# Attention scores of two heads at a time, from both halves of the array's rows, and two z blocks loaded into space that the inverse has left

**Trace summary.** How to read it: one execution, slowest core, us unless ns; L and a number is a source line. 1 busy time by engine, 2 the same in 40 slices (tenths; PEclk the granted TensorE clock), 3 DMA queues, 4 the chain that set the end, 5 groups by cost and what they waited for, 6 DMA issues and landing times.

```text
span 469.6 us, 7375 instructions; the slowest of 8 cores (455.7 to 469.6 us)
## 1 busy us (share of the span) xinstructions
PE 434.4 (92%) x2784; PEld 377.4 (80%) x2784; DVE 346.0 (74%) x508; ACT 292.0 (62%) x493; POOL 37.7 (8%) x46
## 2 busy tenths in 40 slices
PE   2999999999999879999999979998889899999982
PEld 2979999999988769999999746787667688888862
DVE  4966747865888961538659867856898899999785
ACT  5914776557142662735438865667678788687695
POOL 0001205310000691000000000000000000000000
PEclk9998999999999985999999987999999999999998
DMA  7825165541121231064622999669699999999901
GB/s 236 290 68 157 25 112 112 96 63 45 47 89 46 91 136 47 1 225 123 213 91 73 292 347 344 243 210 282 225 279 354 342 334 315 337 335 330 314 7 45
DMA packets 27428, 85.97 MB, mean 183 GB/s; under 512 B 2656, under 2 KB 7040, under 8 KB 27392
## 3 DMA queue, kind: packets, MB, share of 16 engines
q1 hardware_dynamic: 21312, 76.43, 49.4%
q0 software_dynamic: 4736, 4.19, 5.7%
q10 hardware_dynamic: 1344, 4.87, 3.7%
HBM read 84.94 MB, written 0.54 MB: 182 GB/s over the span
## 4 chain that ended last, share of the span: by engine, by line
PE 56%; DVE 21%; ACT 9%; DMA 5%; issue 4%; DVEq 4%; ACTq 1%; SPq 0%
PE acc L1752 12%; PE acc L1556 8%; PE pair_b L1752 6%; DVE kvb L1200 5%; PE one L1593 4%; DMA raw<-blocks 4%; DVE w L641 3%; PE pair_a L1556 3%; PE acc L1542 3%; PE pair_a L1609 2%; DVE Y L1334 2%; DVE solved L1331 2%; ACT gcb L933 2%; PE acc L1550 2%; ACT L809 2%
## 5 line engine op out<-in xcount | busy, mean ns | idle before, releaser
L637 ACT ACTIVATE w<-raw 128x1024 fp32r<-128x1024 f32 x62 | 63.4, 1054 | 25.8 <-DMA raw<-blocks 22.1
L641 DVE TENSOR_TENSOR w<-raw,w 128x1024 fp32r<-128x1024 f32 x62 | 74.0, 1221 | 6.2 <-ACT w L637 6.1
L641 DVE TENSOR_TENSOR wl<-raw,wl 128x1024 fp32r<-128x1024 f32 x54 | 63.4, 1218 | 4.4 <-ACT wl L637 4.3
L1556 PE MATMUL acc<-h_new,w 128*128 128x320 f32 x328 | 58.6, 332 | 0.0
L1556 PEld LDWEIGHTS acc<-h_new,w 128*128 128x128 f32 x328 | 53.6, 205 | 0.1
L637 ACT ACTIVATE wl<-raw 128x1024 fp32r<-128x1024 f32 x54 | 53.3, 1053 | 0.1
L1752 PE MATMUL acc<-wl,hT 128*128 128x512 f32 x192 | 46.8, 393 | 1.3 <-DVE wl L641 1.2
L1752 PEld LDWEIGHTS acc<-wl,hT 128*128 128x128 f32 x192 | 35.5, 188 | 10.1 <-issue 1.8
L1200 DVE SCALAR_TENSOR_TENSOR kvb<-convin,params,kvb 128x1024 f32<-128x1024 f32 x24 | 31.1, 1294 | 3.3 <-ACT kvb L885 1.5
L1556 PE MATMUL pair_a<-h_new,w 128*128 128x320 f32 x184 | 29.3, 309 | 0.0
L809 ACT ACT_TABLE_LOAD x17 | 21.8, 1283 | 9.9 <-DVE kvb L1200 8.3
(11 more groups left out here) (306 smaller groups left out, 859.5 us busy)
## 6 DMA issues: line engine op xcount, KB each, us to landing
raw<-blocks SPq DMA_DIRECT2D x136, 512.0 KB, 11.8
x_sb<-x_t SPq DMA_DIRECT2D x8, 512.0 KB, 10.2
bias<-bias ACTq DMA_DIRECT2D x4, 640.0 KB, 7.4
gcb<-consts POOLq DMA_DIRECT2D x4, 512.0 KB, 5.2
gcb<-gc_rows POOLq DMA_DIRECT2D x4, 512.0 KB, 11.9
gain<-gains ACTq DMA_DIRECT2D x3, 512.0 KB, 9.2
x_res<-x_own ACTq DMA_DIRECT2D x1, 512.0 KB, 6.8
out<-out_sb SPq DMA_DIRECT2D x2, 256.0 KB, 2.2
```

What stands on the lines that cost most here:

```text
L637: nc.scalar.activation(w_part(n, 0), raw_block(n), ACT.Copy).then_inc(hi_made, 1)
L641: nc.vector.tensor_tensor(w_part(n, 1), raw_block(n), w_part(n, 0).bitcast(f32), ALU.subtract).then_inc(lo_made, 1)
L1556: last = mm(bank_of(j)[:, :job.width], w_part(n, a)[:, part * P:(part + 1) * P], h, start=(first and a + b == 0), stop=(end and a == 1))
```

**Starting point.**

| | us |
|---|---|
| median of 3 runs | 472.43 (471.36 to 472.45) |
| the profiled execution, its own time | 471.43 |
| its span on the slowest core (core 6) | 469.6 |
| the fastest core's span (core 2) | 455.7 |
| TensorE busy on core 6 | 434.4 (92%) |
| VectorE busy | 346.0 (74%) |
| ScalarE busy | 292.0 (62%) |

**Task.**

```python
h = rmsnorm(x, g_mix);  proj = h @ w_in        # q,k,v of A | q,k,v of B (before conv) | z | beta, decay | gates a, b
# mixer A, 8 heads of 64: each chunk of 64 tokens sees its own chunk and the 8 before it
scores = (q * 64**-0.5) @ k.T + rel_bias[h, clip(distance)]     # masked outside the band
y_a = softmax(scores) @ v
# mixer B, 4 heads of 128: conv(4)+silu on q, k, v, then a gated delta rule over chunks
o_b = rmsnorm(gated_delta_rule(l2norm(q_b), l2norm(k_b), v_b, g, beta)) * silu(z)
merged = sigmoid(gate_a) * (y_a @ w_branch_a) + sigmoid(gate_b) * (o_b @ w_branch_b)
x = x + merged @ w_out          # then a SwiGLU feed-forward, a per-layer embedding, a last rmsnorm
```

**Modification.** Four things are altered.

1. `scores` now takes a pair of heads. Both heads' 640 keys are multiplied in products of 128 columns that alternate between the lower and the upper half of the array's rows: even tile 0, odd tile 1, even 1, odd 2, even 2, odd 3, even 3, odd 4, even 4, and, after a wait until the last even one is done (`even_ready`), odd 0. The two results stand in three neighbouring banks of `four_banks` (`pair_a` and `one2` made one tensor): even at columns 0 to 640, odd at 896 to 1536, so that only the last even and the first odd product share a bank. A pair is issued in every second slot (`u` = 1, 3, 5), the first one ahead of the slots as before, now also behind `o_made`. The products with the values have one bank left (`one[1]`), and each waits until the one before it is read (`ya_made`).
2. Blocks 24 and 25 (half of z) get two places of their own (`ONCE_AT`), at 114 and 118 KB, the old space of the levels, from the last `tt_final` on. The nine wide places then take 26 to 34. The tile `cq` moves away from there, at the price of a drain ahead of its copies. The stage `kq` on ScalarE waits for the low part of block 25 before it writes `oq` into the same space.
3. The bias loads of heads 4 to 7, until now both issued by ScalarE at step 63, move to steps 64 and 66.
4. ScalarE takes the SiLU of a q column (`conv_q`) one step later, and VectorE makes the low part of block 51 behind that of `yT` rather than ahead of it.

```diff
-RAW_SLOT = [n % EARLY_RAW if n < N_WIDE else (n - N_WIDE + EARLY_RAW) % RAW for n in range(MORE_AT[0])]
-_in_turn = [(MORE_AT[0] - N_WIDE + EARLY_RAW + s) % RAW for s in range(RAW)]
-for _n in range(MORE_AT[0], N_BLOCKS):
+ONCE_AT = (N_WIDE, N_WIDE + 1)
+ONCE = RAW + len(MORE_AT)
+RAW_SLOT = [n % EARLY_RAW for n in range(N_WIDE)] + [ONCE + s for s in range(len(ONCE_AT))]
+_in_turn = [(EARLY_RAW + s) % RAW for s in range(RAW)]
+for _n in range(N_WIDE + len(ONCE_AT), N_BLOCKS):
...
-    for n, step in enumerate((c0 + 10, c0 + 16, last + 2, last + 2)):
+    for n, step in enumerate((c0 + 10, c0 + 16, last + 3, ATTENTION0 - 1)):
         put(step, "bias", n)
...
+                elif n in ONCE_AT:
+                    sp.wait_ge(tt_final, ROUNDS)
...
                     if name == "kq":
                         act.wait_ge(kq_ready, 1)
                         log_exp()
+                        lo_wait(act, ONCE_AT[-1])
...
-                for j in ended_before(step - 1) if step else ():
+                for j in ended_before(step - 2) if step > 1 else ():
                     if JOBS[j].kind == "conv_q":
                         silu(JOBS[j].feature)
...
-                dve.wait_ge(sc_ready, h + 1)
+                dve.wait_ge(sc_ready, h // 2 + 1)
...
-                STT(sc[h % 2][:, :], pair_a[:, 0:WINDOW], A_DIM ** -0.5, bias[:, h, :], ALU.mult, ALU.add
+                STT(sc[h % 2][:, :], four_banks[:, SCORES_AT[h % 2]:SCORES_AT[h % 2] + WINDOW], A_DIM ** -0.5, bias[:, h, :], ALU.mult, ALU.add
...
-            ahead.to(FIRST_LATE - 1)
+            ahead.to(FIRST_LATE - 2)
             dve.wait_ge(yT_hi, 2)
...
-            def scores(h):
-                if h == 0:
+            def scores(p):
+                def tile(odd, n):
+
+                    rows = UPPER if odd else LOWER
+                    begin = SCORES_AT[odd] + n * P
+                    return mm(four_banks[:, begin:begin + P], qa[rows, p, :], ka[rows, p, tile_of(n)], start=True, stop=True)
+
+                if p == 0:
                     emptied(pe, last_query)
                     pe.wait_ge(tt_final, ROUNDS)
+                    pe.wait_ge(o_made, 1)
                 else:
-                    pe.wait_ge(sc_read, h)
-                rows = slice(A_DIM * (h % 2), A_DIM * (h % 2 + 1))
-                for a, e in ((0, BANK), (BANK, WINDOW)):
-                    last = mm(pair_a[:, a:e], qa[rows, h // 2, :], ka[rows, h // 2, a:e], start=True, stop=True)
-                last.then_inc(sc_ready, 1)
+                    pe.wait_ge(sc_read, 2 * p)
+                for n in range(BANK // P):
+                    tile(0, n)
+                    tile(1, n + 1)
+                tile(0, BANK // P).then_inc(even_ready, 1)
+                pe.wait_ge(even_ready, p + 1)
+                tile(1, 0).then_inc(sc_ready, 1)
...
-                if u + 1 < A_HEADS:
-                    scores(u + 1)
+                if u % 2 and u + 1 < A_HEADS:
+                    scores((u + 1) // 2)
...
-                    if v >= 2:
-                        pe.wait_ge(ya_made, v - 1)
+                    if v >= 1:
+                        pe.wait_ge(ya_made, v)
```

More of the change, by code:

```diff
@@ L379 @@
     SILU_ORDER += [n for name, n in STAGES[_step] if name == "silu"]
-    SILU_ORDER += [JOBS[j].feature for j in (ENDED[_step - 2] if _step > 1 else ()) if JOBS[j].kind == "conv_q"]
+    SILU_ORDER += [JOBS[j].feature for j in (ENDED[_step - 3] if _step > 2 else ()) if JOBS[j].kind == "conv_q"]
 SILUS_OF_V = max(SILU_ORDER.index(f) for f in range(B_HEADS)) + 1
@@ L410, in freed @@
             return next(s for s in range(len(PIECES)) if weights_by(s - 1) >= n - EARLY_RAW)
-        t = n - N_WIDE - 1
+        if n in ONCE_AT:
+            return LEVELS0 + 9
+        t = raw_slot(n) - EARLY_RAW - 1
         return LEVELS0 + 8 if t < 0 else RECURSION0 + 3 * t + (0 if t else 2)
-    first = N_WIDE + WIDE_RAW
+    first = N_WIDE + WIDE_RAW + len(ONCE_AT)
     return sorted(range(EARLY_RAW, first), key=lambda n: (freed(n), n)) + list(range(first, N_BLOCKS))
@@ L452, in hybrid_block @@
         convin = [at(f"convin{n}", [P, PAD + S], f32, 96 * K + 4128 * n) for n in range(2)]
-        cq = at("cq", [P, Q_COLS], f32, 121 * K)
+        cq = at("cq", [P, Q_COLS], f32, 100.5 * K)
         va_tok = at("va_tok", [P, 5, PAIRS * P], f32, 104 * K)
@@ L529, in hybrid_block @@
         raw += [at(f"raw{EARLY_RAW + s}", [P, 1024], f32, (60 + 4 * s if s else 203) * K) for s in range(WIDE_RAW)]
-        raw += [at(f"raw{RAW + s}", [P, 1024], f32, o * K) for s, o in enumerate((128, 132, 136, 8, 12, 124))]
+        raw += [at(f"raw{RAW + s}", [P, 1024], f32, o * K) for s, o in enumerate((128, 132, 136, 8, 12, 124, 114, 118))]
         w_early = [[at(f"w{s}_{n}", [P, 1024], f32r, (179 + 8 * s + 4 * n) * K) for n in range(2)] for s in range(EARLY_W)]
@@ L565, in hybrid_block @@
         acc2 = ctx.enter_context(nc.psum_tensor("acc2", [P, 2 * BANK], f32))
-        pair_a = ctx.enter_context(nc.psum_tensor("pair_a", [P, 2 * BANK], f32))
-        one2 = ctx.enter_context(nc.psum_tensor("one2", [P, 2 * BANK], f32))
+        four_banks = ctx.enter_context(nc.psum_tensor("four_banks", [P, 4 * BANK], f32))
+        pair_a, one2 = four_banks[:, 0:2 * BANK], four_banks[:, 2 * BANK:]
+        SCORES_AT = (0, 3 * BANK - WINDOW)
         pair_b = ctx.enter_context(nc.psum_tensor("pair_b", [P, 2 * BANK], f32))
@@ L596, in hybrid_block @@
         x_loaded = [sem(f"x_loaded{k}") for k in range(KT)]
-        raw_loaded = [sem(f"raw_loaded{s}") for s in range(RAW + len(MORE_AT))]
+        raw_loaded = [sem(f"raw_loaded{s}") for s in range(RAW + len(MORE_AT) + len(ONCE_AT))]
         mask_loaded = [sem(f"mask_loaded{s}") for s in range(2)]
@@ L618, in hybrid_block @@
             "kq_ready q_made pT_made qs_ready oq_made gamq_made o_made o_inv_made o_normed yb_made")
-        sc_ready, sc_read, max_made, pr_made, prT_ready, prT_made, oa_ready, ya_made = sems(
-            "sc_ready sc_read max_made pr_made prT_ready prT_made oa_ready ya_made")
+        even_ready, sc_ready, sc_read, max_made, pr_made, prT_ready, prT_made, oa_ready, ya_made = sems(
+            "even_ready sc_ready sc_read max_made pr_made prT_ready prT_made oa_ready ya_made")
         yT_ready, yT_hi, yT_lo, merged_made, mT_ready, mT_hi, mT_lo = sems(
@@ L1227, in empty @@
                         dst = cq[:, :]
+                        dve.drain()
                     else:
@@ L1406, in _ @@
                     dve.drain()
-                    TS(y_tok[0][:, v * A_DIM:(v + 1) * A_DIM], one[u % 2][:, 0:A_DIM], r_sum[:, u % 2:u % 2 + 1], None,
+                    TS(y_tok[0][:, v * A_DIM:(v + 1) * A_DIM], one[1][:, 0:A_DIM], r_sum[:, u % 2:u % 2 + 1], None,
                        ALU.mult).then_inc(ya_made, 1)
@@ L1788, in _ @@
                         pe.wait_ge(o_made, 1)
-                    if v >= 2:
-                        pe.wait_ge(ya_made, v - 1)
+                    if v >= 1:
+                        pe.wait_ge(ya_made, v)
                     for n in range(5):
-                        last = mm(one[v % 2][:, 0:A_DIM], prT[v % 2][:, tile_of(n)],
+                        last = mm(one[1][:, 0:A_DIM], prT[v % 2][:, tile_of(n)],
                                   va_tok[:, n, v * A_DIM:(v + 1) * A_DIM], start=(n == 0), stop=(n == 4))
```

**Outcome.** Run time went down by 3.0%.

The changed kernel takes 457.97 us (median of four executions, 456.23 to 460.76) against 472.44 (471.36 to 472.85) before: the ratio is 0.9703, interval 0.9651 to 0.9754.

The account below looks back on a forecast made before the run. Bound: slowest core 6 (469.6 us), TensorE nearly throughout, held up by a late weight block and half clock. Terms of -13.3 gave 456.3; core 7's 456.9, +4 for half clock, +1.8 above span: 462.7 us, range 457 to 468.

Parts of the forecast that it names:

- The late block and its wait, -3.9: Core 6 near 258 to 275: weight block lands 7.1 us earlier, TensorE's waits of 3.1 and 0.76 us go, -3.9 us.
- The half clock that followed, -5.1: Core 6's scores, behind TensorE's 3.1 us wait for gate_sb: the granted clock no longer falls, -5.1 us.
- SiLU, -1.8: Near 171.82 on core 6: v column goes ahead of the q column's SiLU, TensorE's 1.91 us wait goes, -1.8 us.
- The scores, -3.4: Attention: alternating row halves overlap fully, a pair takes 1.7 us, four pairs 6.8 against 10.2 for eight heads, -3.4 us.
- rival (c): Scores: row halves don't overlap at 128 columns, a pair costs 2.8 us, time 466 us; chance 0.10.
- the slower rival (d): Scores: array runs empty at every change of row half, a pair costs 5.5 us, time 477.9 us; chance 0.03.
- The new wait, +2.0: Ahead of scores of heads 2 and 3: TensorE idles until VectorE's `biased(1)` has read its bank, +2.0 us.
- yT, -1.1: Behind attention: block 51's low part goes behind yT's, for which TensorE waits 1.34 us, -1.1 us.
- The half clock on a slower core, +4: Behind the new 2.0 us wait in attention: 7 to 10 us of half clock on at least one slower core, +4 us.
- The rival that the clock holds (458.7): Attention: the clock holds over the new 2.0 us wait, time 458.7 us; chance 0.22.

Follow-up runs that it names:

- the second profile of the same kernel: The changed kernel run once more, unaltered, beside three variants of pair order and VectorE's queue: ratio 0.9686, median 459.07 us.

**Why the prediction was right or wrong, step by step.**

**The late block and its wait, -3.9**: right. The wait is gone on all cores, through both parts. Counted from SyncE's first issue, the late block lands 7.4 us sooner on average over the cores, for 7.1 forecast, though on core 6 only 5.2 (16.4 us for 21.6). One reading in that sum was off: the bias loads were not ahead of the late block. They were issued at 260.90, 2.65 us behind it, and shared the engines with it; alone, their later start brought 2.1 us and not the 4.0 that their bytes would take. With the z blocks alone 0.8 to 1.8 us of the wait stayed on five cores, where "about 1 us" was said. The bank was empty at 268.1 and not at 272.6, about half of which is that core 6 came to this place 4.9 us earlier rather than 2.6.

**The half clock that followed, -5.1**: the amount was right for core 6 (clock 1.00 throughout), but the cause was only half of the story. The forecast put it down to the wait of 3.1 us alone. The pairs of scores alone, with that wait still there, took most of it away; so did each remedy of the wait with the old scores: the eight cores' mean at the lower clock in attention is 6.8 us before, 2.1 with the pairs alone, 1.7 with the z blocks or the bias loads alone, and 0 with both of these. So much of the gain could be had only once: the four parts that were run alone gain 1.5, 1.1, 1.2 and 1.2 percent, 5.0 in sum; together, and with yT's part, 3.0. The mean span of the eight cores, each time against the old kernel run beside it, says where the overlap is: the pairs gain 6.7 us alone but 2.0 on top of the rest, the z blocks 5.3 and the bias loads 5.6 alone but 6.4 together, while the SiLU gains 2.8 alone and 3.0 on top of the rest.

**SiLU, -1.8**: the wait went as said, on every core, but the term was too small. What it left out is the lower clock behind the wait: core 6 spent 13.7 us there before and none after. From TensorE's arrival at the wait for va_tok to its first scores, core 6 needs 102.6 us where it needed 111.2, 8.6 less; the wait of 1.9 and half of the 13.7 make up 8.7.

**The scores, -3.4**: the mechanism was right, a full overlap and a pause for the shared bank; a pair takes 1.85 us, not 1.7: 4 x 1.85 = 7.4 against 10.2 for eight heads, -2.8. The 18 passes take 1.32 in place of the 1.2 forecast, the last two with the pause 0.49 as forecast. The row of passes that alternate between two row groups (line 1662) had been the right relative. On the Trainium skill's "TensorEngine Tiling (Array Packing)", section "Instruction Overhead" (some 60 cycles for each matmul): no run here shows such a cost. At the full clock a pass of 512 columns is followed by the next after 0.429 us, 0.84 ns a column, one of 128 columns in the old scores after 0.109, 0.85 ns, and in each half of a pair after 0.112, 0.87 ns: a short pass costs 0.002 to 0.005 us more than its share of a long one. Its "Key Properties", tiles that load and multiply in parallel, agree with the two halves' passes that start 0.007 us apart. With 1.85 us a pair, rival (c) with its 2.8 and the slower rival (d) with its 5.5 fell.

**The new wait, +2.0**: its place and its cause were right on every core, 1.3 to 1.4 us in size. On core 6 TensorE arrived 3.9 us earlier than forecast (272.85 - 1.34 = 271.5 for 275.4), VectorE was done 4.6 us earlier (271.98 + 0.82 = 272.8 for 277.4). And 0.9 us of waiting for sc shows up with the old scores as well once gate_sb no longer hides it, so that the pairs added only 0.4.

**yT, -1.1**: right on seven cores, where the wait is 0.2 us for 1.3 and the stretch behind attention 9.3 us in place of 10.4. On core 6, for which it was forecast, 0.8 us of the wait stayed and the stretch is 9.9. No run takes this part alone; every trace without it has the wait of 1.3 us or more.

**The half clock on a slower core, +4**: wrong in size, and the largest part of the 4.7 us by which the forecast of 462.7 was high. It took the length of the stretch, 7 to 10 us, from cores that went on with the old scores. With pairs it is 3.4 us, on three cores, and costs 1.6 (40.7 us of attention on core 7 against 39.15 on core 6). Taking 2.4 off this term and 0.7 off the new wait, and adding 0.6 for the pairs, gives 460.2. For the remaining 2.2 us the lower clock near 170 is the likeliest place: the forecast left it as it was on core 7 (17.1 us before), and no core of this profile has more than 6.8. This is argued and not shown. In the second profile of the same kernel a core did have 17.1 us of it, and that execution took 460.97 us. The rival that the clock holds (458.7) came closest in its number, not in its steps: the clock did fall on three cores, and the SiLU's lost clock is not in its sum. The time lies near the lower end of the range of 457 to 468, which had been set with the SiLU's own half clock in mind; the gain is 14.5 us for a forecast of 9.7.

**What to carry to other kernels.**

Here a stretch at the lower clock belonged to the wait ahead of it and to the work behind it together; before its price is booked to one edit, ask which other edit of the same change would remove it too, and take its length from rows with the work that will stand there afterwards. Where the time is that of the slowest of eight cores, look at all cores' traces for waits that only some turn into lost clock: removing such a wait pays several times its length there and at most its length elsewhere. And where an engine already waits for another, a shorter product mostly lengthens that wait (here 0.53 us a pair, 2.1 in all, of which 0.7 arrived).

**What was not expected of the hardware.**

With each head's products grouped rather than alternated, a pair still takes 2.16 us against 2 x 1.34 for two heads apart: the first pass of the upper half starts, in the records, while three of the lower half are still to come, though it stands behind them in the program. Waits of the same length have different consequences: with the pairs alone, 3.2 us for gate_sb was followed by no lower clock on core 0 and 2.3 us by 3.4 us of it on core 1; and stretches of 17.1 us appear on a core that had waited only 1.1.
